# Moving the context's first step and a routing exponential within the expert stages of a two-layer network

### Which function is being tuned?

```python
def expert_block(args):          # 128 tokens; 8 heads x 16 chosen experts for each token
    tb, eb, gb = args
    act = gelu(einsum('td,ted->te', tb, expert_u[eb]))       # dots with gathered rows
    return einsum('te,ted->td', gb * act, expert_v[eb])      # weighted sums of gathered rows
# gates: softmax of the 16 best scores of a head (the routing exponential)
# context, meanwhile:
x_c = half_ffn(x_c, ...)          # rmsnorm, scale and shift, silu(h @ gate) * (h @ up), down
h_c = rmsnorm(x_c, ...) ...; y_c = fourier_na_mixer(...)     # layer 0; in layer 1 two more half_ffn
```

### What was edited?

The sixth quad (Q = PEQ = 5) had one context step ahead of its gelu and of the sums of the fifth quad, and one behind, in both layers. It now has none ahead and two behind, on TensorE, ScalarE and VectorE alike; all later quads keep theirs. In every quad with a routing exponential, ScalarE now issues it behind that quad's gelu and diagonals instead of ahead of them.

```diff
@@ def spread(n, early, free):
     at = [int(cut * i / first if i < first else cut + (n - cut) * (i - first) / (halves - first)) for i in range(halves)] + [n]
-    return [at[i + 1] - at[i] for i in range(halves)] + [0] * (2 * free)
+    turns = [at[i + 1] - at[i] for i in range(halves)] + [0] * (2 * free)
+    return [0, turns[0] + turns[1]] + turns[2:]
@@ def act_gather(act, L, Q):
             nb, nh = divmod(Q // 4 + 1, PH)
+            act_gelu(act, L, Q)
+            act_diag(act, L, Q)
             if Q % 4 == 1 and nb < NB:
                 act_route_exp(act, L, nb, nh)
-            act_gelu(act, L, Q)
-            act_diag(act, L, Q)
```

### What does the profiler show before the change?

The page is one execution under the profiler, slowest core; times in us unless marked ns, Lnnn a source line. Parts: engine busy times, 40 slices in busy tenths (PEclk is TensorE's granted clock), DMA queues, the critical chain, the costliest instruction groups (busy, mean ns, idle before and its releaser), DMA issues. The chain is left out here.

```text
span 3258.4 us, 43553 instructions
## 1 busy us (share of the span) xinstructions
PE 2971.8 (91%) x15748; PEld 2387.7 (73%) x15748; DVE 2361.6 (72%) x4772; ACT 1018.7 (31%) x2040; POOL 1298.2 (40%) x1213
## 2 busy tenths in 40 slices
PE   8998899887887999989987899959999999999998
PEld 5876566565554687666765676729997999997898
DVE  5776677777887776777777887787754787856564
ACT  2422311111241242231111111135455544445543
POOL 1106677667777211666776767660000010000000
PEclk9999999998989999999999999979999999999999
DMA  9659999999999877999999999986761787851453
GB/s 354 221 200 390 338 409 409 409 408 405 389 394 379 328 234 279 367 362 409 409 409 409 392 409 409 409 349 224 235 225 46 241 283 234 274 172 65 156 184 101
DMA packets 276500, 1003.54 MB, mean 308 GB/s; under 512 B 31952, under 2 KB 32752, under 8 KB 276032
## 3 DMA queue, kind: packets, MB, share of 16 engines
q0 software_dynamic: 173696, 635.85, 50.7%
q1 hardware_dynamic: 100944, 361.15, 31.1%
q10 hardware_dynamic: 1648, 3.78, 0.3%
HBM read 999.57 MB, written 1.05 MB: 307 GB/s over the span
## 5 line engine op out<-in xcount | busy, mean ns | idle before, releaser
L288 PE MATMUL bank<-hT,ring 128*128 128x256 f32 x3744 | 835.5, 381 | 14.4 <-ACT hT L928 12.8
L288 PEld LDWEIGHTS bank<-hT,ring 128*128 128x128 f32 x3744 | 713.8, 191 | 144.6 <-issue 33.8
L414 POOL DMA_INDIRECT gring<-in_expert_u,idx x512 | 642.9, 1256 | 395.3 <-PE bank L584 161.2
L1386 DVE CUSTOM_DVE_ANT_0 gring<-gring,t_tok 128x1024 f32<-128x1024 f32 x512 | 611.3, 1224 | 83.0 <-DMA gring<-in_expert_u,idx 61.8
L584 PE MATMUL bank<-gring,dg 128*128 128x512 f32 x1012 | 523.7, 664 | 153.0 <-DMA gring<-in_expert_v,idx 133.0
L414 POOL DMA_INDIRECT gring<-in_expert_v,idx x512 | 557.0, 1088 | 173.9 <-issue 152.5
L1705 DVE TENSOR_TENSOR wl<-ring,wr 128x1024 fp32r<-128x1024 f32 x309 | 377.4, 1223 | 209.9 <-ACT wr L1700 209.6
L584 PEld LDWEIGHTS bank<-gring,dg 128*128 128x128 f32 x1012 | 207.6, 213 | 407.4 <-issue 371.2
L1366 DVE SCALAR_TENSOR_TENSOR x<-gring,wts,x 128x1024 f32<-128x1024 f32 x259 | 332.7, 1284 | 234.8 <-DMA gring<-in_expert_v,idx 163.4
L1709 PE MATMUL bank<-hr,wr 128*128 128x258 f32 (+1 forms) x1512 | 430.1, 284 | 0.8 <-DVE hT L1690 0.6
L1711 PE MATMUL bank<-hr,wl 128*128 128x258 f32 (+1 forms) x1512 | 426.7, 282 | 0.0
(11 more groups left out here) (330 smaller groups left out, 3674.5 us busy)
## 6 DMA issues: line engine op xcount, KB each, us to landing
ring<-in_stream SPq DMA_DIRECT2D x679, 512.0 KB
lat_ada<-in_ada POOLq DMA_DIRECT2D x66, 512.0 KB, 5.4
t_tok<-in_ada POOLq DMA_DIRECT2D x56, 512.0 KB, 5.5
gring<-in_ada POOLq DMA_DIRECT2D x56, 512.0 KB, 5.9
gring<-in_expert_u,idx POOLq DMA_INDIRECT x512
gring<-in_expert_v,idx POOLq DMA_INDIRECT x512
na_bias_sb<-in_na_bias POOLq DMA_DIRECT2D x1, 4096.0 KB, 15.2
x<-in_x SPq DMA_DIRECT2D x2, 512.0 KB, 4.4
```

Of the source, the lines that this page charges most:

```text
L288: last = pe.matmul(out, w[:, k * P:(k + 1) * P], act_T[:, k, :], start=(k == 0), stop=(k == KD - 1))
L414: pool.indirect_dma_start(out=gring[:, N % GR, :], out_offset=None, in_=table, in_offset=bass.IndirectOffsetOnAxis(ap=idx[:, b, 4 * (Q % 3 ...
L1386: dve.tensor_tensor_reduce(out=rows, in0=rows, in1=t_tok[:, b, :], scale=1.0, scalar=0.0, op0=ALU.mult, op1=ALU.add, accum_out=pre[:, Q % ...
```

### How fast was the old version?

| what | value |
|---|---|
| timed runs | 3261.37, 3265.21 (median), 3276.11 us |
| profiled execution, span from first to last instruction | 3258.4 us |
| TensorE busy | 2971.8 us (91%) |
| VectorE busy | 2361.6 us (72%) |
| ScalarE busy | 1018.7 us (31%) |
| GpSimd busy | 1298.2 us (40%) |
| DMA, mean over the span | 308 GB/s |
| mean granted TensorE clock | 0.962 |

### What was expected?

Memory traffic was taken to bound the expert stages; 3 us staying in each layer, 6 us in all, and 0 for the exponential gave 3259 us, with 3250 to 3267 holding it 8 times in 10.

### Faster or slower?

New time over old: 0.9968, so close to no change.

The changed kernel takes 3251.88 us in the median of 22 runs (3243.05 to 3264.8), the kernel before 3263.74 us in the median of 22. The ratio of the two is 0.9968, with a 95% interval of 0.9959 to 0.9977: 10.4 us less (0.0032 x 3263.74), between 7.5 and 13.4 us. One of the 22 runs of the kernel before took 7679.64 us; it is left out of the ratio, which is taken over all the other runs and not from the two medians. The median lies 7 us under the 3259 us forecast and inside the range of 3250 to 3267 us; 1.5 us of the 7 come from the base, as the median before was 3265.21 us in the three runs known to the prediction and is 3263.74 us here.

The account below looks back on a forecast made before the run.

Parts of the forecast that it names:

- What bounds the kernel here: Expert stages, 420 to 600 us: memory traffic bounds, DMA busy 1.03 at 409 GB/s; gains only where transfers run dry.
- When the transfers start again: Start of the context's stream: fifth quad's sums about 5.6 us earlier, transfers opening at about 342.5 instead of 347.98.
- What is given back: Norm between fifth and next quad delays TensorE's next sums: about half of 5.6 us lost, 3 us stay per layer.
- The exponential was put at 0: Other quads with an exponential: gelu mostly waits for its dots, so moving the exponential changes no transfer, 0.
- the price: Gelu rival, sixth quad: VectorE's 14.78 us wait for the gelu is what counts; no chance given.
- The slower way: Tanh held up some 3 us in each of 30 quads, a third reaching buffers: 30 us up, 3295 us.

### Why the prediction came out right in its main line, and where it was off

**The main cause.** The change gains 10.4 us (ratio 0.9968) because in each layer TensorE now takes the fifth quad's sums ahead of the context's first step, so that the gather buffers that these sums read come free and GpSimd restarts its gathers 5.6 us (layer 0) and 5.8 us (layer 1) earlier, which fills a hole in the transfers; 5.0 and 4.8 us of that lead are still there twenty gathers later. With TensorE's order alone put back, the kernel took 3267.7 us against 3261.81 before (ratio 1.0011), although every other part of the change was kept.

- **What bounds the kernel here** was said rightly: memory traffic. The stretch from 420 to 600 us moves 409 GB/s in both kernels, and the hole at the start of the context's stream filled: from 204 to 320 GB/s between 340 and 350 us in layer 0, from 278 to 335 GB/s between 1400 and 1410 us in layer 1.
- **When the transfers start again** was said rightly: 5.6 us earlier, from the context's matmuls and their wait (4.75 + 0.87 us). GpSimd's wait for TensorE fell from 10.22 to 5.60 us, and measured from the last copy of scores its restart moved from 8.08 to 2.45 us.
- **What is given back was mis-sized.** The step that failed: "about half of the 5.6 us is given back there as a second, shorter gap, and that 3 us stay in each layer". Of 5.6 and 5.8 us only 0.6 and 1.0 us were given back by the twentieth gather; 5.0 and 4.8 us stayed, and where the prediction added up 6 us, 10.4 us were measured. Of the norm only its sixteen matmuls stand ahead of TensorE's next sums, and after its restart GpSimd has eight gathers to issue before it needs the buffers that those sums free. In layer 0 these took 11.6 us and covered it: the eighth was issued at 353.94 us, the sums were over at 354.2, the ninth went out at 355.21 without a wait. The short gap that did come hung on VectorE, whose dots of the eighth quad stood behind the norm's scaling: GpSimd stood idle for 1.50 and 0.46 us ahead of the thirteenth and fourteenth gathers. The term should have been taken from the issue of those eight gathers, not from a share.
- **A longer second gap opens once the gelu is late.** With ScalarE's order alone put back, so that the context's step stands ahead of the sixth quad's gelu again, GpSimd restarted as early as with the change but then waited 3.61 us for VectorE's dots, which stand behind that gelu, and the gain was 4.2 us (ratio 0.9987). TensorE's order makes the lead, ScalarE's keeps it; what VectorE's order adds was not tested alone.
- **The exponential was put at 0, and that held.** Moved alone it gave 0.9999 (0.9989 to 1.001), though VectorE's wait for the sixth quad's gelu was 3.1 us shorter. That wait, VectorE's longest in this stretch before (14.78 us), was not the price: with TensorE's order alone put back it was down to 6.09 us, and the gain was gone all the same. With the step alone moved the ratio was 0.9975, with both parts 0.9968; the intervals overlap, so whether the exponential adds some 2 us on top of the step isn't settled.
- **The slower way did not come about.** The prediction's case for a slower kernel held that a table load before and after the exponential would delay the context's tanh by 3 us in each of 30 quads. The load before it is there; the one after it isn't ahead of the tanh. ScalarE's timeline of the changed kernel in a later quad:

```profile
389.76 1.28 ACT L898 ACT_TABLE_LOAD   x1
391.05 0.31 ACT L898 ACTIVATE gates<-bestv,nmax 128x16 f32<-128x16 f32 x1
391.27 0.18 ACT L898 ACTIVATION_READ_ACCUMULATOR gates<-bestv,nmax 128x1 f32 x1
391.36 0.36 ACT L956 ACTIVATE gs<-bank 128x256 f32<-128x256 f32 x1
391.74 1.28 ACT L906 ACT_TABLE_LOAD   x1
```

The tanh (L956) follows the exponential at once, and the load for the next gelu comes behind it: a delay of 1.6 us (391.36 - 389.76). In 13 of the 30 quads with an exponential a tanh comes right behind it in this way, and in none of them is there a load in between; in the other 17 something else follows. That the exponential moved alone took 0.9999 of the time before shows that even this delay cost nothing that can be measured. The Trainium skill's page "ScalarE: Activation LUTs" (section "Table sets: the hidden batching unit") puts tanh into the same set as exp, so that no load stands between the two; this trace agrees, with the exponential at 391.05 and the tanh at 391.36 us.

### What carries over to other kernels?

In a stage bound by transfers, look for the stretch where they run dry and ask which engine frees the buffer that the next transfer needs: here that engine's order was what counted, and the longest wait of another engine cost nothing that could be measured. When work is put behind that release, compare its length, on every engine that frees buffers, with the time that the issuing engine needs for the transfers already free; what is longer can open a second gap. Distances from an event common to both traces, averaged over a score of transfers further on, then give an estimate of the gain that will stay; a single one is off by some us.

### What did the runs show of the hardware?

GpSimd's gathers of 512 KB follow each other at about 1.24 us in the quickest stretches (350.22, 351.46, 352.70, 353.94 us in the changed kernel); right after the restart two intervals were 1.83 and 2.29 us. Eight gathers took 11.6 us there, long enough to hide the squares and the sixteen matmuls of a norm. A lead of some 5 us a layer, won in such a hole, was still 3.8 and 4.0 us at the last gathers of the two layers, behind stretches at 409 GB/s.
